# Linear products of two token streams: one product of 512 columns per weight chunk in place of two of 256

**Profile.** One profiled execution on the slowest core, in us unless ns is written; L12 is line 12 of the kernel. 1 busy time (PEld: TensorE's weight loads), 2 busy tenths in 40 slices (PEclk: granted clock), 3 DMA queues, 4 the chain that ended last, 5 costly groups with the idle time before them and its releaser, 6 DMA issues. The chain is left out here.

```text
span 4309.1 us, 81220 instructions
## 1 busy us (share of the span) xinstructions
PE 4143.2 (96%) x30523; PEld 3788.8 (88%) x30549; DVE 3030.3 (70%) x5239; ACT 1803.5 (42%) x2671; POOL 32.3 (1%) x54
## 2 busy tenths in 40 slices
PE   9998999989997899999999999999998899999998
PEld 8977999879895699999888899998886699999887
DVE  5566565555525469787888698878885579787887
ACT  4345343343324344444333444443333444444333
POOL 0000000000000000000000000000000000000000
PEclk9999999999999999999999999999999999999999
DMA  6644656436320157555776475557771166556775
GB/s 233 218 147 158 233 196 234 147 131 232 130 88 21 41 180 227 189 178 193 233 236 214 165 228 192 177 189 233 235 232 62 61 203 221 184 177 200 234 235 186
DMA packets 298273, 783.61 MB, mean 182 GB/s; under 512 B 32912, under 2 KB 132240, under 8 KB 297232
## 3 DMA queue, kind: packets, MB, share of 16 engines
q1 hardware_dynamic: 298000, 779.78, 55.1%
HBM read 728.27 MB, written 51.38 MB: 181 GB/s over the span
## 5 line engine op out<-in xcount | busy, mean ns | idle before, releaser
L262 ACT ACTIVATE ring_hi<-ring 128x1024 fp32r<-128x1024 f32 x1173 | 1243.9, 1061 | 2032.1 <-PE banks L283 1308.4
L268 DVE TENSOR_TENSOR ring_lo<-ring,ring_hi 128x1024 fp32r<-128x1024 f32 x1173 | 1437.5, 1226 | 674.6 <-ACT ring_hi L262 661.4
L279 PE MATMUL banks<-h_parts,ring_hi 128*128 128x256 f32 x4824 | 1207.2, 288 | 17.0 <-ACT ring_hi L262 15.8
L280 PE MATMUL banks<-h_parts,ring_hi 128*128 128x256 f32 x4824 | 1184.2, 283 | 0.0
L279 PEld LDWEIGHTS banks<-h_parts,ring_hi 128*128 128x128 f32 x4824 | 924.5, 192 | 32.0 <-issue 27.9
L280 PEld LDWEIGHTS banks<-h_parts,ring_hi 128*128 128x128 f32 x4824 | 925.9, 192 | 0.3
L294 PE MATMUL banks<-h_parts,ring_hi 128*128 128x512 f32 x3048 | 764.6, 393 | 0.9 <-DVE h_parts L1948 0.8
L283 PE MATMUL banks<-h_parts,ring_lo 128*128 128x256 f32 x4824 | 679.6, 284 | 3.9 <-DVE ring_lo L268 3.6
L294 PEld LDWEIGHTS banks<-h_parts,ring_hi 128*128 128x128 f32 x3048 | 548.7, 189 | 100.6 <-issue 2.3
L283 PEld LDWEIGHTS banks<-h_parts,ring_lo 128*128 128x128 f32 x4824 | 622.9, 192 | 8.5 <-DVE ring_lo L268 8.5
L297 PEld LDWEIGHTS banks<-h_parts,ring_lo 128*128 128x128 f32 x3048 | 416.4, 191 | 29.8
(11 more groups left out here) (240 smaller groups left out, 3792.8 us busy)
## 6 DMA issues: line engine op xcount, KB each, us to landing
ring<-peer_u_dram SPq DMA_DIRECT2D x384, 512.0 KB, 3.3
ring<-peer_v_dram SPq DMA_DIRECT2D x384, 512.0 KB, 3.8
big<-mod_w_dram SPq DMA_DIRECT2D x96, 512.0 KB, 4.5
act_store<-acts_out SPq DMA_DIRECT2D x384, 128.0 KB, 2.5
scratch<-act_store SPq DMA_DIRECT2D x384, 128.0 KB, 3.6
ring<-ffn_gate_dram SPq DMA_DIRECT2D x88, 512.0 KB, 3.6
ring<-ffn_up_dram SPq DMA_DIRECT2D x88, 512.0 KB, 3.2
ring<-ffn_down_dram SPq DMA_DIRECT2D x88, 512.0 KB, 3.4
```

The lines of the kernel that those rows point to most:

```text
L262: self.nc.scalar.activation(self.hi[:, n % 2], self.ring[:, self.slot(j)], ACT.Copy).then_inc(self.count("tile_hi").sem, 1)
L268: self.nc.vector.tensor_tensor(self.lo[:, self.slot(j)], self.ring[:, self.slot(j)], self.hi[:, n % 2].bitcast(F32), ALU.subtract).then_in ...
L279: self.nc.tensor.matmul(out, w, b_hi, start=opens and m == 0, stop=False)
L280: self.nc.tensor.matmul(out, w, b_lo, start=False, stop=False)
```

**Starting point.**

- time, median of 3 runs: 4310.96 us (4310.29 to 4311.14)
- the profiled execution: 4310.94 us, span 4309.1 us
- TensorE products busy: 4143.2 us (96%), 30523 instructions
- TensorE weight loads busy: 3788.8 us (88%)
- VectorE busy: 3030.3 us (70%)
- ScalarE busy: 1803.5 us (42%)
- mean granted TensorE clock: 0.988 of full speed

**Task.**

```python
def even_mixer_2(hx, hc, w_in, w_out, ...):
    ...
    qa, ka, va, qb, kb, vb = split(hx @ w_in, S)
    qac, kac, vac, qbc, kbc, vbc = split(hc @ w_in, hc.shape[1])
    ...
    y = jnp.concatenate([oa, ob], axis=-1) @ w_out
    yc = jnp.concatenate([oac, obc], axis=-1) @ w_out if need_ctx else None
    return y, yc

def odd_mixer_2(hx, hc, w_in, w_out, sink, cos, sin, need_ctx):
    ...
    q, k, v = split(hx @ w_in, S)
    qc, kc, vc = split(hc @ w_in, hc.shape[1])
```

**Patch.** The two streams' halves become two parts of one tensor that spans both old places, at a fixed distance of 10240 elements of a partition, and nothing moves. The context's part lies first. A product takes as its moving operand 256 columns of the context and 256 of x in one access pattern, and fills the whole PSUM bank, with the context in its first half. The copy to SBUF becomes two operations of 256 columns, which put the streams back in their old order; the additions read the swapped halves. Tiles that only x meets stay as they were.

```diff
--- before.py
+++ after.py
@@ -153,8 +153,10 @@
 
 
         end = at_big + 4 * (BIG - 2 * KD * T)
-        self.parts = [sb("h_parts", [P, 2, KD, T], F32R),
-                      nc.alloc_sbuf_tensor_at("h_parts_ctx", [P, 2, KD, T], F32R, offset=end)]
+        sb("h_parts", [P, 2 * KD * T], F32R)
+        apart = 2 * KD * T + RING * D + 2 * D
+        self.streams = nc.alloc_sbuf_tensor_at("h_parts_both", [P, 2 * apart], F32R, offset=end)
+        self.parts = [self.streams[:, s * apart:s * apart + 2 * KD * T].rearrange("p (h c t) -> p h c t", h=2, t=T) for s in (1, 0)]
         self.x = sb("x_t", [P, KD, T])
         self.ctx = sb("ctx_t", [P, KD, T])
         self.vec = sb("vec", [P, VECS])
@@ -207,6 +209,13 @@
 
         first = VEC["lam"][0] + 32 * c + 8 - 2 * g
         return self.vec[:, first:first + 32]
+
+    def both_streams(self, half, c):
+
+
+        at = self.streams[:].rearrange("p (s n) -> p s n", s=2)
+        first = (half * KD + c) * T
+        return at[:, :, first:first + T]
 
     def region(self, first, *shape):
 
@@ -918,10 +927,12 @@
         def _(pe):
             def one(j, i, n):
                 pe.wait_ge(taken.sem, taken.after(n) + (1 - RING))
-                for s in range(met(j)):
-                    h = k.parts[s]
-                    last = k.three(pe, j, i, [(k.ps[:, j % RING, s * T:(s + 1) * T], c, h[:, 0, c], h[:, 1, c])
-                                              for c in range(KD)], True)
+                if met(j) == 2:
+                    out = k.ps[:, j % RING].rearrange("p (s t) -> p s t", s=2)
+                    last = k.three(pe, j, i, [(out, c, k.both_streams(0, c), k.both_streams(1, c)) for c in range(KD)], True)
+                else:
+                    h = k.parts[0]
+                    last = k.three(pe, j, i, [(k.ps[:, j % RING, 0:T], c, h[:, 0, c], h[:, 1, c]) for c in range(KD)], True)
                 last.then_inc(done.sem, 1)
 
             each(pe, 0, one)
@@ -930,8 +941,12 @@
         def _(act):
             def keep(n, bank, width):
                 act.wait_ge(done.sem, done.after(n) + 1)
-                place = dst[:, n] if width == streams * T else dst[:, n, 0:width]
-                nc.scalar.activation(place, k.ps[:, bank, 0:width], ACT.Copy).then_inc(taken.sem, 1)
+                if width == 2 * T:
+                    nc.scalar.activation(dst[:, n, T:2 * T], k.ps[:, bank, 0:T], ACT.Copy)
+                    nc.scalar.activation(dst[:, n, 0:T], k.ps[:, bank, T:2 * T], ACT.Copy).then_inc(taken.sem, 1)
+                else:
+                    place = dst[:, n] if streams == 1 else dst[:, n, 0:T]
+                    nc.scalar.activation(place, k.ps[:, bank, 0:T], ACT.Copy).then_inc(taken.sem, 1)
 
             def one(j, i, n):
                 k.split_hi(act, j, i)
@@ -949,7 +964,7 @@
                 dve.wait_ge(done.sem, done.after(n) + 1)
                 for s, (stream, gain) in enumerate(add):
                     last = nc.vector.scalar_tensor_tensor(
-                        stream[:, n], k.ps[:, bank, s * T:(s + 1) * T], gain[:, n:n + 1] if gain is not None else 1.0,
+                        stream[:, n], k.ps[:, bank, (streams - 1 - s) * T:(streams - s) * T], gain[:, n:n + 1] if gain is not None else 1.0,
                         stream[:, n], ALU.mult, ALU.add)
                 last.then_inc(taken.sem, 1)
 
```

**Effect.** The kernel needs nearly the same time, 0.30% less.

| | before | after |
|---|---|---|
| time, median of 7 runs | 4311.14 us (4309.50 to 4316.19) | 4301.23 us (4294.97 to 4303.11) |
| ratio, 95% interval | | 0.9970 (0.9959 to 0.9981) |
| span of the profiled execution | 4309.1 us | 4299.7 us |
| TensorE products | 30523 | 29925 |
| TensorE products busy | 4143.2 us | 4137.6 us |

The kernel became faster, by 9.9 us between the medians. Set beside 21 more runs of the kernel before, 11 more runs of the changed one gave 9.1 us and a ratio of 0.9977 (0.9968 to 0.9986). Between the means of the runs the difference is 12.8 us in the first comparison and 10.2 us in the second. That the kernel is faster is clear of the noise. Both ratios lie beyond the 0.2% within which the prediction had put it, but the upper ends of both intervals (0.9981 and 0.9986) lie inside it.

The account below looks back on a forecast made before the run. The prediction took TensorE to set the pace in the 26 tiles that meet both streams. Wider products save 8.3 us and second copies cost 0.2 us, so -8.1 us gives 4302.9 us, range 4300.8 to 4305.8.

Parts of the forecast that it names:

- the 0.2% within which the prediction had put it: Whole kernel: a saving of 0.19%, just inside the bound of 0.2%, which lies at 4302.3 us; chance of same 0.61.
- That TensorE bounds these stretches and all that it saves reaches the end: 26 tiles meeting both streams: TensorE fills 55.00 of 55 us; loads and other engines have room; saving 8.3 us.
- That a tile takes 5.44 us, read from the value products next to it: Tiles meeting both streams: 24 products of 512 columns take 5.44 us instead of 5.76, saving 0.32 us a tile.
- That two rows of 256 columns 40 KB apart cost nothing: Moving operand of the merged products: line 294 already reads two such rows and shows no price, so nothing charged.
- The half-rate reading: Merged products: distant rows stream at half rate, some 430 ns; tile 10.3 us, kernel near 4430 us; slower given 0.05.
- That the second copy costs 0.1 us in each of the two products that keep their result: Last tile of each of these two products: two copies replace one, hidden elsewhere; about 0.1 us each, 0.2 us.
- That nothing else moves the time, and that the kernel would therefore most likely stay within 0.2%: Whole kernel: -8.3 + 0.2 = -8.1 us, no new wait; chances faster 0.34, same 0.61, slower 0.05.
- the near side: Whole kernel: time counted as the same, saving inside the 0.2% bound at 4302.3 us; chance 0.61.

**Why the prediction was right in its mechanism and wrong in its verdict.**

**The main cause of the measured gain.** Where both streams meet a weight tile, TensorE sets the pace, and 24 products of 512 columns take 5.44 us where 48 of 256 columns took 5.76 us. A product of 256 columns occupies TensorE for 120 ns and one of 512 for 226.7 ns; 256 columns at 2.4 GHz are 106.7 ns and 512 are 213.3 ns, so each product costs 13.3 ns beyond its columns, and 24 of these go from each of 26 tiles: 8.3 us of the 9.9 us measured. With the products of each tile run four times over, the wide form was faster by 32.7 us (4727.23 against 4759.93 us), 8.2 us for one pass. With all of the change except the wide products the kernel took 4311.36 us (ratio to the kernel before 0.9995, 0.9986 to 1.0004), so putting the wide products in gave 7.3 us by the medians and 8.6 us by the means. The gain hangs on the product width in the main; what lies beyond it is told below.

**That TensorE bounds these stretches and all that it saves reaches the end: right.** In the window from 1190 to 1245 us its products fill 55.00 of 55 us after the change as before it, and copies and additions are still released by it.

**That a tile takes 5.44 us, read from the value products next to it: right to the hundredth.** The trace after has 5.44 us in steady state, in the even input and in the even output.

**That two rows of 256 columns 40 KB apart cost nothing: right.** Records of these products last 0.39 us as those of the other 512-column products do, and with 96 of them in a row per tile they stand 226.6 ns apart. The half-rate reading, named as the strongest way to a slower kernel, did not occur.

**That the second copy costs 0.1 us in each of the two products that keep their result: right in kind, and smaller.** Both copies take 0.66 us where one took 0.60, and with the new layout and the old products the even input took 94.56 us in place of 94.50, so it is 0.06 us each.

**That nothing else moves the time, and that the kernel would therefore most likely stay within 0.2%: wrong, and this is the step that failed.** The sum had two terms, the product width and the second copies. It put at nothing, without a reason, what else the change brings with its layout, and the spells of low clock, which fall differently from run to run. It came to 8.1 us, or 0.19% of the time, 0.5 us short of the bound at 8.6 us, and the prediction gave 0.61 to the near side. Measured were 9.9 us between the medians, ratio 0.9970 (0.9959 to 0.9981), and again 9.1 us, ratio 0.9977 (0.9968 to 0.9986); between the means it was 12.8 and 10.2 us. The two terms themselves were sized well: 8.3 - 0.12 = 8.2 us by what was measured, and the products run four times over give the same 8.2. One piece that the sum lacked shows in the traces. From the last addition of the even output to ScalarE's next operation it took 1.05 us before and 0.78 us with the new layout, with old products and with new ones, which makes the sum 8.5 us. And a sum that stands 0.5 us from a bound can't say on which side the time falls, when single runs of one kernel lie 7 to 10 us apart; the chances should have been near even. Both measured times, 4301.23 and 4304.11 us, lie inside the stated range of 4300.8 to 4305.8 us. The second owes that to luck in part: the kernel before came out at 4313.21 us beside it, 2 us above the 4310.96 us that the forecast started from.

**What lies between 8.5 us and what was measured stays open.** The two profiles differ by 9.4 us, of which 6.7 lie in the three products that the change touches (94.50 to 91.09, 49.00 to 46.22 and 36.96 to 36.41 us) and 2.7 in stages that it leaves alone. There the granted clock differs from run to run: from 2400 to 2412 us it was 0.86 before and 1.00 after, from 3926 to 3936 us 0.83 and 1.00. In the even input it was the other way, and the first tile took 8.60 us where 6.96 us were due, which took back 1.6 us. The products are not shown to cause this spell: it stands there in all three profiles of kernels with wide products, and also with the old products run four times over, but neither in the kernel before nor with the new layout alone. The Trainium skill, "TensorE: Matmul & The Clock Gate", Part 1, says that how many products run at the low clock before it goes up is run-variable for one and the same kernel. This case's traces agree in kind, as the low clock falls elsewhere in another execution of one kernel: the changed kernel profiled twice has its spans at 4299.7 and 4297.5 us, mean granted clock 0.988 and 0.990, and the value products right behind the even input ran at 0.83 (1260 to 1270 us) in one and at 1.00 (1257 to 1268 us) in the other. Fewer spells of low clock do not explain the rest of the time, though: in the second comparison the mean granted clock over the runs is 0.988 for both kernels, and runs at the same granted clock still differ by 9.7 to 10.9 us. The layout alone measured 1.9 us (medians) below the kernel before, with an interval from 6.0 us faster to 1.7 us slower. So what is left of the gain, 0.6 and 1.4 us by the medians and 1.7 and 4.3 us by the means, may belong to it or to chance, and no run here decides that; an extra of 5 us does not fit the 32.7 us by which the wide form won with four times the products.

**What to carry to other kernels.**

When TensorE sets the pace and two products meet the same weights, make them one of up to 512 columns: here that was worth 13.3 ns for each product taken away, 5.6% of a tile's time, and the operands may lie in two places at a fixed distance. Look for the wanted form elsewhere in the trace first; its spacing (not the length of its records) gave the new pace to the hundredth. Where the sum ends next to a bound, give both sides like chances, and look at the scatter of single runs before leaning on a tenth of a per cent. When the measured gain is larger than the sum, time the change without its main part too: here the sum explained about 8 of 9 to 13 us, and the rest could not be placed.

**What the runs showed of the hardware.**

**The part of a product beyond its columns is 13.3 ns at 2.4 GHz and nothing at 1.2 GHz.** In a stretch of low clock the wide products of the changed kernel stand 0.43 us apart, the mere columns (512 / 1.2 GHz = 426.7 ns), and narrow ones 0.21 us (256 / 1.2 GHz = 213.3 ns); merging saves nothing there. Timeline of TensorE, the changed kernel profiled again, then the kernel with four-fold narrow products, each in the first tile of the even input:

```profile
1171.18 0.63 PE L289 MATMUL banks<-h_parts_both,ring_hi 128*128 128x512 f32 x1
1171.61 0.63 PE L288 MATMUL banks<-h_parts_both,ring_hi 128*128 128x512 f32 x1
1172.04 0.63 PE L289 MATMUL banks<-h_parts_both,ring_hi 128*128 128x512 f32 x1
```

```profile
1171.08 0.41 PE L279 MATMUL banks<-h_parts,ring_hi 128*128 128x256 f32 x1
1171.29 0.41 PE L280 MATMUL banks<-h_parts,ring_hi 128*128 128x256 f32 x1
1171.51 0.41 PE L279 MATMUL banks<-h_parts,ring_hi 128*128 128x256 f32 x1
```

The Trainium skill, "TensorE: Matmul & The Clock Gate", section "Wait — 56ns, not 53.3ns?", has the same pattern, a fixed cost that shows only at the 2.4 GHz level, but with about 2.5 ns. The measurement decides: for these fp32r products, each with a weight load of its own, it is 13.3 ns.

**At 128 columns the product is hardly shorter than at 256.** At granted clock 1.00 a product of 128 columns took 112 ns and one of 256 columns 120 ns. The Trainium skill, "TensorE: Matmul & The Clock Gate", section "LDWEIGHTS", gives the number of columns over 1.2 GHz for a weight load, which for 128 columns is 107 ns. The pace of 112 ns, with one load for each product, agrees with loads that set it; that they do is not shown by a run of its own. At granted clock 0.50 it was 213 ns for 128 columns and also for 256.

**Full records do not mean a full clock.** With products of 128 columns the granted clock fell to 0.50 near 1171 us, in the first tile, 2 us after the first product, and stayed there through 318.00 of 318 us in which the records show TensorE busy without a gap. The fall itself is not peculiar to them: with four times the products, narrow or wide, and in the changed kernel the clock fell in the same tile too (0.83 from 1168 to 1178 us with the fourfold narrow ones, below), but there it was back at 1.00 by 1175 us.

```profile
1168.00:1178.00 10.00, 8.53 (x58) 8.53 (x59) 2.38 (x3) 2.00 (x2) 0.00 (x0) 0.83 0.01 2
```

Nor does the clock always fall with them. In the odd input they ran 20 us at 1.00, right behind products of 256 columns and without a gap, while TensorE had sat idle for 1.76 and 1.55 us just before the two long stretches. The low clock cost far more than the expected pace of the loads: 353.5 us where 102 us were expected. What about these products kept the clock low was not tried further.
